# Delta net of a hybrid block: preparation and inversion in one block, handed on chunk by chunk

**Profile.** The page is one execution under the profiler, slowest core; times in us unless marked ns, Lnnn a source line. Parts: engine busy times, 40 slices in busy tenths (PEclk is TensorE's granted clock), DMA queues, the critical chain, the costliest instruction groups (busy, mean ns, idle before and its releaser), DMA issues.

```text
span 2719.8 us, 28480 instructions
## 1 busy us (share of the span) xinstructions
PE 2336.9 (86%) x9248; PEld 1533.5 (56%) x9248; DVE 1591.9 (59%) x3408; ACT 706.6 (26%) x1912; POOL 1487.4 (55%) x1052
## 2 busy tenths in 40 slices
PE   8999899899989988889888889888777777777776
PEld 7888678788878868767664434444233233222222
DVE  1266691434430668632278777887778777555555
ACT  2111552215421230232232222222223222111112
POOL 6777377676567743076356565565544544334331
PEclk9999999999999998989999999999999999999999
DMA  4223002222222210021169999999999999999996
GB/s 144 93 93 100 9 9 93 93 93 86 95 79 92 99 41 1 1 93 62 47 261 421 421 421 421 418 407 415 421 421 423 421 422 421 421 421 422 421 421 264
DMA packets 105899, 646.35 MB, mean 238 GB/s; under 512 B 12721, under 2 KB 15153, under 8 KB 39601
## 3 DMA queue, kind: packets, MB, share of 16 engines
q0 software_dynamic: 73728, 536.90, 47.6%
q1 hardware_dynamic: 31776, 106.87, 11.6%
q10 hardware_dynamic: 272, 1.05, 0.1%
HBM read 640.58 MB, written 4.19 MB: 237 GB/s over the span
## 4 chain that ended last, share of the span: by engine, by line
DMA 31%; PE 10%; DVE 5%; POOL 2%; issue 1%; ACT 1%; POOLq 0%; DVEq 0%
DMA peer_row<-in_peer_uv,peer_ids 31%; PE bank L3123 7%; DVE peer_row L3068 2%; PE bank L281 2%; POOL peer_row L3045 1%; PE bank L2817 1%; POOL w_parts L229 1%; ACT peer_diag L3102 1%; POOL w_parts L227 1%; DVE peer_weight L3060 1%; DVE peer_top_i L2636 0%; DVE peer_top_v L2632 0%; DVE peer_place L2636 0%; DVE peer_sc_left L2639 0%; PE bank L2778 0%
## 5 line engine op out<-in xcount | busy, mean ns | idle before, releaser
L3123 PE MATMUL bank<-peer_row,peer_diag 128*128 128x512 f32 x2048 | 965.0, 617 | 269.2 <-ACT peer_diag L3102 267.6
L3045 POOL DMA_INDIRECT peer_row<-in_peer_uv,peer_ids x512 | 580.1, 1133 | 651.8 <-PE bank L3123 611.7
L3123 PEld LDWEIGHTS bank<-peer_row,peer_diag 128*128 128x128 f32 x2048 | 379.6, 194 | 824.6 <-ACT peer_diag L3102 431.6
L3068 DVE CUSTOM_DVE_ANT_0 peer_row<-peer_row,peer_h_tok 128x1024 f32<-128x1024 f32 x512 | 639.9, 1254 | 333.7 <-DMA peer_row<-in_peer_uv,peer_ids 332.7
L208 POOL TENSOR_TENSOR w_parts<-ring,zero 128x1024 fp32r<-128x1024 f32 x156 | 295.3, 1893 | 230.8 <-PE bank L281 114.3
L211 POOL TENSOR_TENSOR w_parts<-ring,w_parts 128x1024 fp32r<-128x1024 f32 x156 | 373.5, 2394 | 29.1 <-POOL w_parts L208 29.1
L3106 ACT ACTIVATE peer_acts<-peer_dots 128x2 f32<-128x2 f32 x256 | 52.1, 204 | 739.6 <-DVE peer_dots L3068 739.6
L3102 ACT ACTIVATE peer_diag<-ident,peer_weight 128x128 f32<-128x128 f32 x512 | 177.5, 394 | 226.1 <-DVE peer_weight L3060 221.9
L257 PE MATMUL bank<-ssm_h_high,w_parts 128*128 128x512 f32 x512 | 157.9, 389 | 0.8 <-DVEq L645 0.8
L257 PEld LDWEIGHTS bank<-ssm_h_high,w_parts 128*128 128x128 f32 x512 | 96.1, 188 | 20.9 <-DVEq L645 1.0
L257 PE MATMUL bank<-hyb_h_high,w_parts 128*128 128x512 f32 x320 | 100.1, 394 | 0.8 <-DVEq L645 0.8
(11 more groups left out here) (560 smaller groups left out, 3779.1 us busy)
## 6 DMA issues: line engine op xcount, KB each, us to landing
ring<-in_weights SPq DMA_DIRECT2D x180, 512.0 KB, 3.2
peer_row<-in_peer_uv,peer_ids POOLq DMA_INDIRECT x512, 25.3
resid<-in_x SPq DMA_DIRECT2D x4, 512.0 KB, 8.1
out<-resid SPq DMA_DIRECT2D x4, 512.0 KB, 7.7
xa_mem<-in_mem ACTq DMA_DIRECT2D x1, 1024.0 KB, 5.2
xa_kept<-xa_v_out SPq DMA_DIRECT2D x1, 1024.0 KB, 6.0
xa_kept<-xa_k_out SPq DMA_DIRECT2D x1, 1024.0 KB, 3.8
xa_v<-xa_kept SPq DMA_DIRECT2D x1, 1024.0 KB, 4.7
```

What stands on the lines that cost most here:

```text
L3045: pool.indirect_dma_start(self.rows[row][:, :], None, self.m.ins["peer_uv"], bass.IndirectOffsetOnAxis(ap=self.choice.ids[:, t, slot:slot ...
L3068: dot = dve.tensor_tensor_reduce(mine, mine, self.tokens(slot_of(j)[0]), 1.0, 0.0, ALU.mult, ALU.add, self.dots[:, h % 4, r:r + 1])
L3123: mm = pe.matmul(self.m.banks[2 * t + half][:, :], self.diag[:, j % (2 * GROUP), :], self.rows[row][:, D + half * 512:D + (half + 1) * 512 ...
```

**Starting point.**

| | us |
|---|---|
| device time, median of 3 runs | 2721.81 (2717.55 to 2721.88) |
| span of the profiled execution | 2719.8 |
| stretch of the first two delta-net blocks, about 991 to 1115 us of the span | 124 |
| busy in that stretch: TensorE / VectorE / ScalarE / GpSimd | 102.67 / 100.76 / 15.19 / 32.09 |
| mean share of the DMA engines busy in that stretch | 0.00 |
| mean granted TensorE clock in that stretch, as a share of full speed | 0.90 |
| TensorE / VectorE / ScalarE / GpSimd busy, whole span | 2336.9 / 1591.9 / 706.6 / 1487.4 |

**Reference program.**

```python
def gated_delta_rule(q, k, v, log_alpha, beta):
    # q, k l2-normed; all in chunks of lc tokens
    q = q * dk ** -0.5
    gc = jnp.cumsum(log_alpha, axis=-1)
    causal = idx[:, None] >= idx[None, :]
    strict = idx[:, None] > idx[None, :]
    decay = jnp.exp(jnp.where(causal, gc[..., :, None] - gc[..., None, :], -jnp.inf))
    kb = k * beta[..., None]
    a = jnp.where(strict, jnp.einsum('nbhid,nbhjd->nbhij', kb, k) * decay, 0.0)
    t_inv = lax.linalg.triangular_solve(a + eye, eye, left_side=True, lower=True, unit_diagonal=True)
    u = t_inv @ (v * beta[..., None])
    w = t_inv @ (kb * jnp.exp(gc)[..., None])
    qk = jnp.einsum('nbhid,nbhjd->nbhij', q, k) * decay
    def step(state, xs):
        v_new = u_c - w_c @ state
        o = qd_c @ state + qk_c @ v_new
        state = state * gl_c[..., None, None] + jnp.einsum('bhld,bhle->bhde', kd_c, v_new)
        return state, o
```

**Modification.**

- The first two blocks become one, with the same streams in a new order. The segment matmul, exponential and following work of a chunk wait for that chunk's cut product alone; the products of keys with keys come before the decays. Queries and values are turned between the stages of the inversion.
- The masks `near` are cut out of the strictly triangular `after` instead of full blocks. The passes that multiplied the exponential by `upto` and A by `before` are left out of VectorE's stream; the products of queries with keys are masked by `upto` on GpSimd afterwards.
- ScalarE scales A by `a_scale` head by head, and takes over the copies of X2 and of the values. The sums of squares of the queries stay there, later. VectorE reads the keys for their squares from the bank and from the copy.
- I - X2 is made by GpSimd after the second stage instead of by VectorE in it.
- The last level leaves out its fifth product, whose result is not read.

In the diff below, runs of removed lines (they stand in the kernel above) and the semaphores' declarations are left out.

```diff
@@ -1648,129 +1648,9 @@
     a_scale = sb("gdn_a_scale", [P, TT * GH])
     v_scale = sb("gdn_v_scale", [P, TT * GH])
     qk_t = sb("gdn_qk_t", [P, TT, GH * P])
...
+    cum = sb("gdn_cum", [P, 2, TT * GH])
     near = sb("gdn_near", [P, 4, P])
     per4 = lambda ap: ap.rearrange("p (h n) -> p h n", h=GH)
-    with ExitStack() as cb:
...
-        block = cb.enter_context(nc.Block())
...
@@ -1786,124 +1666,213 @@
         (W1, X2, [("copy", W3)]),
     ]
 
...
+    def next_level(L, last):
+
+        products = [
             (W3, L, [("copy", W1)]),
             (L, W3, [("copy", W4), ("minus", X1)]),
             (W1, W4, [("plus", X2)]),
             (X2, W2, [("copy", W1)]),
...
         ]
...
+        if not last:
+            products.append((X1, W1, [("copy", W2)]))
+        return products + [(W1, X1, [("copy", W3)])]
+
+    inversion = first_level + next_level(near_part, False) + next_level(far_part, True)
+    LAST = len(inversion)
+    SQUARED, MINUS = 1, 4
     with ExitStack() as cb:
         sem = lambda n: m.sem(cb, n)
...
+        pe_done, bank_read, parts_ready, inputs_ready = (sem("gdn_pe_done"), sem("gdn_bank_read"), sem("gdn_parts_ready"),
+                                                         sem("gdn_inputs_ready"))
+        ones_side, other_side = [m.banks[n] for n in (4, 5, 6, 0)], [m.banks[n] for n in (1, 2, 3, 7)]
+        small_bank = m.banks[7]
+        cum_bank, log_bank = small_bank[:, 0:2 * TT * GH], small_bank[:, 2 * TT * GH:3 * TT * GH]
+
+        def bank_of(stage, ch):
+            return (ones_side if stage <= SQUARED or stage % 2 else other_side)[ch]
+
         block = cb.enter_context(nc.Block())
...
 
         @block.tensor
         def _(pe):
...
+            mat = lambda X, ch: (lambda h: X[:, ch, h * P:(h + 1) * P])
+            chunk = lambda X, ch: (lambda h: X[:, h, ch * P:(ch + 1) * P])
+
+            def turn(bank, of, done):
+                for n in range(4):
+                    mm = pe.transpose(bank[:, n * P:(n + 1) * P], of(n), m.ident[:, :])
+                mm.then_inc(done, 1)
+
+            def four(bank, lhs, rhs, done):
                 for h in range(GH):
                     mm = pe.matmul(bank[:, h * P:(h + 1) * P], lhs(h), rhs(h), start=True, stop=True)
...
+                mm.then_inc(done, 1)
+
+            of_head = lambda X, h: (lambda t: X[:, h, t * P:(t + 1) * P])
+            for h in range(GH):
+                turn(m.banks[h], of_head(k_ch, h), k_turned)
             for ch in range(TT):
...
+                if ch == TT - 1:
+                    pe.wait_ge(k_squared, 1)
+                four(ones_side[ch], chunk(k_ch, ch), chunk(k_ch, ch), kk_done)
+            pe.wait_ge(la_ready, 1)
+            pe.matmul(cum_bank[:, 0:TT * GH], m.upto[:, :], la[:, :], start=True, stop=True)
+            pe.matmul(cum_bank[:, TT * GH:], m.ones[:, :], la[:, :], start=True, stop=True).then_inc(cum_done, 1)
+            gates.tensor_cumulate(pe, log_bank)
             for ch in range(TT):
...
+                pe.wait_ge(cut_ready, ch + 1)
+                if ch < TT - 1:
+                    pe.wait_ge(k_squared, ch + 2)
+                else:
+                    pe.wait_ge(cum_read, 1)
+                pe.matmul(other_side[ch][:, :], m.after[:, :], qk_t[:, ch, :], start=True, stop=True).then_inc(seg_done, 1)
             for ch in range(TT):
...
+                pe.wait_ge(w2_ready, ch + 1)
+                turn(ones_side[ch], mat(W2, ch), w2_turned)
+            for ch in range(TT):
+                four(other_side[ch], chunk(k_ch, ch), chunk(q_ch, ch), qk_done)
+                pe.wait_ge(x1_ready, ch + 1)
+                turn(ones_side[ch], mat(X1, ch), x1_turned)
+            for h in range(GH):
+                pe.wait_ge(qk_read, h + 1)
+                turn(other_side[h], of_head(conved, 2 * GH + h), v_turned)
+            for stage, (lhs, rhs, _outs) in enumerate(inversion):
+                if stage == SQUARED:
                     for h in range(GH):
...
+                        pe.wait_ge(v_copied, h + 1)
+                        turn(other_side[h], of_head(q_ch, h), q_turned)
+                if stage == MINUS:
+                    pe.wait_ge(x2_minus, 1)
+                if stage == len(first_level):
                     pe.wait_ge(parts_ready, TT)
                 for ch in range(TT):
...
+                    if stage == 0:
+                        pe.wait_ge(x2_copied, ch + 1)
+                    else:
+                        pe.wait_ge(bank_read, TT * (stage - 1) + ch + 1)
+                    if stage == SQUARED + 1:
+                        pe.wait_ge(q_squared, ch + 1)
+                    four(bank_of(stage, ch), mat(lhs, ch), mat(rhs, ch), pe_done)
             pe.wait_ge(inputs_ready, 1)
             for ch in range(TT):
...
+                pe.wait_ge(bank_read, TT * (LAST - 1) + ch + 1)
+                four(bank_of(LAST, ch), lambda h: k_in[:, ch, h, :], mat(W3, ch), pe_done)
             pe.wait_ge(inputs_ready, 2)
             for ch in range(TT):
...
+                pe.wait_ge(bank_read, TT * LAST + ch + 1)
+                four(bank_of(LAST + 1, ch), mat(W3, ch), lambda h: v_tok[:, ch, h, :], pe_done)
 
         @block.scalar
         def _(act):
+            step = m.steps(act, m.act_step)
+            act.wait_ge(biased, 1)
+
+            step(act.activation(tmp[:, 1, :], tmp[:, 0, :], ACT.Abs))
+            step(act.activation(tmp[:, 1, :], tmp[:, 1, :], ACT.Exp, scale=-1.0))
+            act.activation(rows[:, 1, :], rows[:, 1, :], ACT.Exp)
+            gates.scalar_exp(act, step)
+            act.activation(tmp[:, 1, :], tmp[:, 1, :], ACT.Ln, bias=1.0).then_inc(logged, 1)
+            gates.scalar_log(act)
+            act.activation(beta[:, :], small[:, :, GH:2 * GH], ACT.Sigmoid).then_inc(logged, 1)
             for ch in range(TT):
...
+                act.wait_ge(seg_done, ch + 1)
+                act.activation(W1[:, ch, :], other_side[ch][:, :], ACT.Exp).then_inc(exp_ready, 1)
+            act.wait_ge(a_ready, 1)
+            for ch in range(TT):
+                act.wait_ge(w2_turned, ch + 1)
+                for h in range(GH):
+                    here = slice(h * P, (h + 1) * P)
+                    far = act.activation(far_part[:, ch, here], ones_side[ch][:, here], ACT.Copy,
+                                         scale=a_scale[:, ch * GH + h:ch * GH + h + 1])
+                far.then_inc(far_ready, 1)
+            for ch in range(TT):
+                act.wait_ge(x1_turned, ch + 1)
+                act.activation(X2[:, ch, :], ones_side[ch][:, :], ACT.Copy).then_inc(x2_copied, 1)
+            act.wait_ge(cum_read, 2)
+            act.activation(grow[:, :], cum[:, 0, :], ACT.Exp).then_inc(grow_ready, 1)
+            act.activation(whole[:, :], cum[:, 1, :], ACT.Exp)
+            act.activation(to_end[:, :], tmp[:, 3, :], ACT.Exp).then_inc(end_ready, 1)
+            for h in range(GH):
+                act.wait_ge(v_turned, h + 1)
+                act.activation(v_tok[:, :, h, :], other_side[h][:, :].rearrange("p (t n) -> p t n", t=TT), ACT.Copy)\
+                   .then_inc(v_copied, 1)
+            for h in range(GH):
+                act.wait_ge(q_turned, h + 1)
+                for t in range(TT):
+                    sq = act.activation(k_in[:, t, h, :], other_side[h][:, t * P:(t + 1) * P], ACT.Square,
+                                        accum_out=sums[:, 0, t * GH + h:t * GH + h + 1])
+                sq.then_inc(q_squared, 1)
             act.activation(k_inv[:, 1, :], k_inv[:, 0, :], ACT.Sqrt).then_inc(root_ready, 1)
+            m.keep(step)
 
         @block.vector
         def _(dve):
             step = m.steps(dve, m.dve_step)
+            t3 = lambda ap: ap.rearrange("p (t h) -> p t h", t=TT)
+            by_tile = lambda ap: ap.rearrange("p (t n) -> p t n", t=TT)
+            dve.tensor_tensor(t3(tmp[:, 0, :]), small[:, :, 0:GH], again(rows[:, 0, :], TT), ALU.add).then_inc(biased, 1)
+            gates.vector_biases(dve)
+
+            def keys(h):
+                dve.wait_ge(k_turned, h + 1)
+                dve.tensor_copy(k_tok[:, :, h, :], by_tile(m.banks[h][:, :])).then_inc(k_copied, 1)
+                dve.wait_ge(k_copied, h + 1)
+                for t in range(TT):
+                    sq = dve.tensor_tensor_reduce(v_tok[:, t, h, :], m.banks[h][:, t * P:(t + 1) * P], k_tok[:, t, h, :], 1.0, 0.0,
+                                                  ALU.mult, ALU.add, sums[:, 1, t * GH + h:t * GH + h + 1])
+                sq.then_inc(k_squared, 1)
+
+            keys(0)
+            keys(1)
+            dve.wait_ge(logged, 1)
+            step(dve.scalar_tensor_tensor(tmp[:, 0, :], tmp[:, 0, :], 0.0, tmp[:, 1, :], ALU.max, ALU.add))
+            dve.scalar_tensor_tensor(t3(la[:, :]), t3(tmp[:, 0, :]), -1.0, again(rows[:, 1, :], TT), ALU.mult, ALU.mult)\
+               .then_inc(la_ready, 1)
+            gates.vector_log_f(dve)
+            keys(2)
+            keys(3)
```

(138 more changed lines are left out.)

58 lines of the change are left out of this document (3 added, 55 removed).

**Forecast.** No transfer was taken to bound the stretch: TensorE and VectorE hand work to each other, so an earlier end moves everything behind it. Gains 18 + 4 + 3.6 - 2, some 24 us, gave 2698 us, 80% range 2688 to 2709.

**Effect.** Faster: a run takes 0.99% less time than it did.

| | before | after |
|---|---|---|
| device time, median, us | 2720.7 (4 runs) | 2693.2 (4 runs, 2692.05 to 2693.67) |
| ratio of after to before | | 0.9901, 95% interval 0.9888 to 0.9915 |
| span of the profiled execution, us | 2719.8 | 2690.3 |
| part of that span from the block's first transpose to the first matmul of the recurrence, us | 124.54 | 98.30 |
| rest of that span, us | 2595.3 | 2592.0 |

By the medians the kernel is 27.5 us faster. Between the two profiled executions, 26.24 us lie in the stretch that the change touches. The rest of the span differs by 3.3 us between them; over the eight kernels of this study it lies between 2592.0 and 2596.0 us, so nothing is read into that.

The account below looks back on a forecast made before the run.

Parts of the forecast that it names:

- that term: Preparation up to the first inversion product: 17 us from decays instead of 33.5, decays about 1.5 us earlier, 18 us gained.
- The second term: First inversion product's end to the fourth product: 15 us become about 11, VectorE's X2 pass going to GpSimd, 4 us gained.
- The third term: Inversion's last level: the product left out gains 3.6 us.
- What was given back: Loss set against the gains: small VectorE operations queued behind GpSimd's long multiplies, about 2 us.
- The way it could have ended slower: GpSimd holds VectorE throughout: 16 squares at 1.05 us (13 us more), four 3 us chain waits; 2723 us, slower 0.02.

**Why the prediction was right, and where its steps were not.**

The forecast was 2698 us from a gain of 24 us, in the preparation and inversion of the delta net; measured were 2693.2 us and a gain of 27.5 us by the medians, with 26.24 us in that stretch of the profiled executions.

**Main cause.** The chain from the start of the block to the first product of the inversion (the first of its stages, each 32 matmuls for all four chunks) became shorter: the segment matmuls no longer stand behind work that they do not need, and two mask passes per chunk are gone from VectorE's stream. It took 39.93 us before and 21.88 after, 18.05 gained, as the forecast had it (18: the decays 1.5 us earlier, and 17 us from them to the product, where the trace has 17.1 from the first cut product). It comes in two parts.

- 10.04 us up to the first segment matmul. GpSimd's cut products, which wait for the log decays, started 1.68 us earlier, with one ScalarE table load less ahead of them. With the merged block cut in two again at that place alone, the segment matmuls started 2.28 us later and the kernel took 2700.46 us; so the boundary, with the wait for all four chunks at it, was a small part. The larger (10.04 - 1.68 - 2.28, an estimate of some 6 us by difference) is the work that used to stand ahead of it. In the kernel before the cut products ended at 1002.2 us. But for a few small operations of ScalarE only VectorE went on, with the squares, which took 6.8 us in all, the values' copies and small operations, up to 1008.6; then the block ended, and the segment matmuls started at 1009.2:

```profile
1004.64 2.47 DVE L1720 COPY gdn_v<-bank 128x512 f32<-128x512 f32 x4
...
1008.39 0.25 DVE L1747 RECIPROCAL gdn_q_inv<-gdn_sums 128x16 f32<-128x16 f32 x1
```

That share is read from the timelines and was not run alone. Making the squares of the kernel before fast, without moving any work, brought the segment matmuls only 0.9 us forward.

- 8.01 us from there to the first product. With the two triangular mask passes put back on VectorE the first product came 4.99 us later, and the kernel took 2701.39 us: they are the largest single item. The eight segment matmuls took 3.68 us instead of 5.43: their granted clock was 1.00, where it had been 0.66 behind 8.59 us without a matmul. That is 1.75 us. These two leave about 1.3 us of the 8.01: 0.35 are the scaling, below, and no run accounts for the rest.

**One reason behind that term was wrong.** The forecast also counted the scaling of A on ScalarE, beside VectorE, toward it. With the scaling back on VectorE the first product moved by 0.35 us only (2696.09 us in all). What follows the scaling on VectorE are the passes that cut the diagonal blocks out of A. They read two SBUF tensors, and while GpSimd cuts the other blocks out beside them they take 1.56 to 1.76 us in the kernel after, where one alone takes 0.69. With the scaling back between them they took 1.04 to 1.26 us, and the time from the end of the first to the end of the fourth was 5.25 us in both kernels. That GpSimd holds them is read from the timelines; no run here took its products away. So the 18 us agree in part by luck: a reason worth 0.35 us was counted in, and the 1.75 us of the clock were not.

**The second term was too small.** From the first product's end to the fourth product 4 us were forecast and 6.4 measured: 15.2 us fell to 8.7, not to 11. The estimate added VectorE's double eviction (two passes over each bank) to the products' time; in the trace it starts with the first chunk, and the third and fourth products each started 3.6 us after the one before, at TensorE's own pace. The mechanism was right, and larger than the one pass of 2.9 us that the forecast named, since another took 3.19: in the kernel before, with only GpSimd's three long multiplies held back until VectorE's I - X2 passes were done, those passes took 0.68 us each, this part shrank by 6.0 us, and the kernel took 2712.88 us instead of 2720.01.

**The clock had no term.** The first product itself took 6.21 us at a granted clock of 0.59 before, and 3.74 us at 1.00 after: 2.5 us more gained, which no term of the forecast held. The Trainium skill, in "TensorE: Matmul & The Clock Gate", Part 1, gives TensorE two levels, 1.2 GHz when it has been idle and 2.4 GHz when it has been busy. The traces agree, since the stretches looked at average between 0.54 and 1.00 of full clock, and the lowest ones stand behind pauses of TensorE.

**The third term was right.** From the tenth product to the recurrence, where the product was left out, 3.6 us less were forecast and 3.57 measured (41.39 to 37.82 us).

**What was given back was twice as much.** The forecast took 2 us for small VectorE operations queued behind GpSimd; 4.28 us were lost between the fourth and the tenth product. An operation on 16 columns, the first step of the queries' inverse norm, was held for 4.34 us by a multiply and a memset of GpSimd, TensorE waited 3.07 us, and its next product took 5.19 us instead of 3.74. With the two operations of that norm moved four products later, where GpSimd is done, the operation took 0.16 us, this part shrank by 4.7 us, and the kernel took 2689.71 us. So the hold cost 4.7 us; the 4.28 are what is left beside 0.4 us gained in the fourth product, 4.15 us before and 3.74 after.

The terms add up: 18.05 + (6.4 + 2.5) - 4.28 + 3.57 = 26.24 us, of which 18 + 4 - 2 + 3.6 were forecast. The errors had opposite signs, gains too small by 4.9 us (the second term and the clock) and a loss too small by 2.3, so that the total missed by 2.6 us where the errors without their signs make 7.2.

**The way it could have ended slower did not come.** It needed all 16 squares of the keys at 1.05 us beside GpSimd, and four waits of 3 us. One such wait came, of 3.07 us. The squares ran every 0.21 us, and the new code reads one operand from the bank. In the kernel before, with that operand changed and the banks given back only after the squares, they took 0.21 us as well, beside the same cut products of GpSimd. It brought no time there (ratio 1.0001, 0.9991 to 1.0010), as VectorE then waited 1.55 us for transposes. The Trainium skill says in "SBUF — State Buffer", "Who interferes with whom", that VectorE and GpSimd share a pair of ports as an exclusive lock, that an operation with two SBUF inputs meets it while GpSimd reads, and that one with at most one SBUF input, outside the two-port modes, does not. The traces agree: 1.05 us against 0.21 us for the same squares.

**What to carry to other kernels.**

Where VectorE and GpSimd work side by side, look at which VectorE operations read SBUF alone and where GpSimd's long ones fall; let the operation on the chain read a bank, or start GpSimd's work when the chain has passed: one added wait of GpSimd gained 7.1 us in the kernel before, 6.6 of them in this stretch, with no work removed. Before moving work to an idle engine, find what paces the chain, since putting four passes back on VectorE moved it by 0.35 us. Price a wait of TensorE with what its clock does afterwards, and compare landmarks in the traces besides the medians: a boundary that delayed TensorE by 2.3 us cost 5.4 us in the stretch, and 7.3 by the medians.

**What was not expected of the hardware.**

- A small operation with a single SBUF input can be held longer than a large one. The 128x16 operation of the inverse norm waited through the end of GpSimd's multiply and through the memset behind it, 4.34 us, and did not get in between the two; it took 4.34 or 4.35 us in three other kernels with the same order as well. Of VectorE's I - X2 passes over 512 columns in the kernel before, the longest took 3.19 us. The Trainium skill, in "SBUF — State Buffer", "Who interferes with whom", lists this kind of operation (`tensor_scalar`) among those that can enter a mode with both ports and then contend with GpSimd. The traces agree: 0.16 us with GpSimd done, 4.34 beside it.
- The same pause of TensorE costs differently. Behind waits of 3.07 to 3.08 us the same product took 5.19, 5.77, 6.57 and 6.67 us in four kernels, and 3.74 us without the wait. Granted clocks of its stretch were 0.71 where it took 5.19 us and 0.54 where it took 6.67. What decides between the four no run here shows.

Busy time by stretch in the kernel after with the scaling back on VectorE: the pause, then the product.

```profile
1043.40:1046.40 3.00, 0.00 (x1) 0.00 (x0) 2.93 (x5) 0.00 (x0) 1.39 (x1) 0.87 0.01 3
1046.40:1053.00 6.60, 6.52 (x33) 6.52 (x34) 5.50 (x10) 0.00 (x0) 0.00 (x0) 0.54 0.00 0
```
